# Reordering the first expert queries and moving the table copies in a two-block transformer kernel

**Profile.** One profiled execution on the slowest core, in us unless ns is written; L12 is line 12 of the kernel. 1 busy time (PEld: TensorE's weight loads), 2 busy tenths in 40 slices (PEclk: granted clock), 3 DMA queues, 4 the chain that ended last, 5 costly groups with the idle time before them and its releaser, 6 DMA issues.

```text
span 1661.9 us, 19088 instructions
## 1 busy us (share of the span) xinstructions
PE 1486.2 (89%) x7179; PEld 1081.3 (65%) x7179; DVE 1092.0 (66%) x2004; ACT 667.7 (40%) x1134; POOL 299.0 (18%) x352
## 2 busy tenths in 40 slices
PE   7999999999999999999999999889777877777776
PEld 6888898888888788888899875544333333333332
DVE  5766655677675576666756767655677767766755
ACT  5545443787354455454563533222222222222211
POOL 1000000211000000000010024224443333333330
PEclk9999999999999999999999999999899999999998
DMA  8899999658689799999997799979999999999995
GB/s 280 288 358 360 360 349 359 244 203 283 251 272 304 251 323 356 351 350 296 366 317 247 236 330 371 400 287 371 423 422 421 422 422 422 422 422 422 422 422 217
DMA packets 197894, 566.08 MB, mean 341 GB/s; under 512 B 18725, under 2 KB 112042, under 8 KB 165034
## 3 DMA queue, kind: packets, MB, share of 16 engines
q1 hardware_dynamic: 158128, 293.88, 52.3%
q0 software_dynamic: 36864, 268.45, 39.1%
q10 hardware_dynamic: 2810, 2.52, 0.5%
HBM read 563.77 MB, written 135.27 MB: 421 GB/s over the span
## 4 chain that ended last, share of the span: by engine, by line
PE 53%; DMA 21%; DVE 13%; ACT 6%; issue 4%; DVEq 2%; POOL 1%; SPq 0%; another core or an unknown queue 0%; ACTq 0%; POOLq 0%
PE ps L426 52%; DMA GS<-both_tables,AR 12%; DMA RAW<-both_tables,AR 5%; DVE WL L1826 3%; DMA AR<-both_tables,AR 3%; ACT WH L1293 3%; DVE GS L2577 1%; POOL GS L2740 1%; DMA RAW<-in_w_in_dram 1%; ACT AR L1776 1%; DVEq L2496 1%; DVEq L2409 1%; DVE XX L1882 0%; DVE AR L2091 0%; DVE AR L2112 0%
## 5 line engine op out<-in xcount | busy, mean ns | idle before, releaser
L426 PE MATMUL ps<-XX,WH 128*128 128x256 f32 (+1 forms) x1872 | 465.0, 328 | 9.6 <-DVE XX L1882 5.3
L1826 DVE TENSOR_TENSOR WL<-RAW,WH 128x2048 fp32r<-128x2048 f32 x135 | 309.8, 2294 | 189.0 <-ACT WH L1293 188.5
L426 PE MATMUL ps<-GS,AR 128*128 128x512 f32 x658 | 322.8, 642 | 82.2 <-ACT AR L1776 79.2
L426 PE MATMUL ps<-XX,WL 128*128 128x256 f32 x1288 | 363.3, 282 | 0.0
L426 PEld LDWEIGHTS ps<-XX,WH 128*128 128x128 f32 x1872 | 314.3, 190 | 46.9 <-issue 5.9
L426 PEld LDWEIGHTS ps<-GS,AR 128*128 128x128 f32 x658 | 131.4, 205 | 265.4 <-issue 157.0
L1293 ACT ACTIVATE WH<-RAW 128x2048 fp32r<-128x2048 f32 x129 | 247.1, 1915 | 97.7 <-PE ps L426 79.1
L2577 DVE CUSTOM_DVE_ANT_0 GS<-GS,ps 128x1024 f32<-128x1024 f32 x166 | 202.1, 1217 | 114.8 <-DMA GS<-both_tables,AR 112.9
L426 PEld LDWEIGHTS ps<-XX,WL 128*128 128x128 f32 x1288 | 245.4, 191 | 0.7
L2740 POOL DMA_INDIRECT GS<-both_tables,AR x166 | 159.1, 958 | 277.6 <-PE ps L426 244.8
L1787 ACT ACTIVATE AR<-AR 128x4 f32<-128x4 f32 x64 | 13.2, 207 | 409.1 <-DVE AR L2577 406.2
(11 more groups left out here) (368 smaller groups left out, 1656.6 us busy)
## 6 DMA issues: line engine op xcount, KB each, us to landing
both_tables<-in_peer_u_dram SPq DMA_DIRECT2D x64, 1024.0 KB, 14.1
both_tables<-in_peer_v_dram SPq DMA_DIRECT2D x64, 1024.0 KB, 13.9
RAW<-in_ffn_w_gu_dram SPq DMA_DIRECT2D x44, 1024.0 KB, 10.8
RAW<-in_w_in_dram SPq DMA_DIRECT2D x39, 1024.0 KB, 12.7
RAW<-in_ffn_w_down_dram SPq DMA_DIRECT2D x22, 1024.0 KB, 12.0
RAW<-in_w_out_dram SPq DMA_DIRECT2D x12, 1024.0 KB, 6.6
RAW<-in_xa_wkv_dram SPq DMA_DIRECT2D x8, 1024.0 KB, 5.7
RAW<-in_xa_wq_dram SPq DMA_DIRECT2D x4, 1024.0 KB, 8.7
```

Source lines behind the costliest of these rows:

```text
L426: return nc.tensor.matmul(out_, lhsT, rhs, start=start, stop=stop, skip_group_check=True)
L1826: nc.vector.tensor_tensor(conv(1, k, kt), v, conv(0, k, kt).bitcast(F32), ALU.subtract).then_inc(S["lo"], 1)
```

**Starting point.**

- median of 3 runs: 1663.26 us (1663.14 to 1665.22)
- profiled execution: its own time, its span: 1663.14 us, 1661.9 us
- granted TensorE clock, mean: 0.971
- busy: PE, DVE, ACT, POOL: 1486.2, 1092.0, 667.7, 299.0 us
- DMA: 566.08 MB, mean 341 GB/s
- first and last gather issued: 968.5 us, 1625.7 us
- chain that ended last: PE 53%, DMA 21%, DVE 13%, ACT 6%

**Reference program.**

```python
def peer_layer(h, w_q, keys, u, v):
    q = (h @ w_q).reshape(B, S, PEER_HEADS, 2, PEER_KEY_DIM)          # 8 heads, 2 x 128
    sc = jnp.einsum('bshpd,phnd->bshpn', q, keys).astype(jnp.float32)  # 128 keys
    v1, i1 = lax.top_k(sc[..., 0, :], PEER_TOPK)                       # 16
    v2, i2 = lax.top_k(sc[..., 1, :], PEER_TOPK)
    cand = (v1[..., :, None] + v2[..., None, :]).reshape(B, S, PEER_HEADS, PEER_TOPK * PEER_TOPK)
    cidx = (i1[..., :, None] * PEER_N_KEYS + i2[..., None, :]).reshape(B, S, PEER_HEADS, PEER_TOPK * PEER_TOPK)
    best, pos = lax.top_k(cand, PEER_TOPK)
    idx = jnp.take_along_axis(cidx, pos, axis=-1)
    gates = jax.nn.softmax(best, axis=-1)
    ...
    def expert_block(args):
        ht, it, gt = args
        ue = jnp.take(u, it, axis=0)
        act = jax.nn.gelu(jnp.einsum('tkd,td->tk', ue, ht), approximate=False)
        ve = jnp.take(v, it, axis=0)
        return jnp.einsum('tk,tkd->td', gt * act, ve)
```

**Modification.** There are two parts. The copies start at load 16 instead of 10, there are two behind each of the 23 loads from `MEM` (n = 55) on, and so the last goes out behind load 120 instead of 137. In the PEER layer the queries and scores of heads 0 and 1 for the second token half are made at once at the end of `query()` instead of between the items; the tiles of the other heads come eight items earlier (tile 3 four to eight items earlier); the early spot over `W3` is gone, so that six instead of seven are there at the start; and the items at which the spots under the query weights join the ring (`OPEN`) are new. VectorE evicts the transposed second half inside its first choice of experts and not after item 0.

```diff
-    COPIES, COPY_FROM = 128, 10
+    COPIES, COPY_FROM = 128, 16
...
-    SC = [ar(8704 - 2048 * i, 16, P) for i in range(2)]
+    SC = [ar(8192 - 2048 * i, 16, P) for i in range(2)]
...
-    spots.append(ar(4608, 2 * D))
-    OVER_W3 = len(spots) - 1
...
-    SCHEDULE = [("query", 0), ("tile", (2, 0)), ("tile", (2, 1)), ("items", range(0, 1)), ("turn", 1), ("items", range(1, 4)),
-                ("evict", 2), ("first", 0), ("scores", 2), ("items", range(4, 6)), ("keep", 2), ("evict_first", 0),
-                ("first", 1), ("items", range(6, 8)), ("evict_first", 1), ("items", range(8, 10)), ("score_first", 0),
-                ("score_first", 1), ("items", range(10, 11)), ("keep_first", 0), ("keep_first", 1)]
-    j = 11
-    for i in range(3, 8):
-        t = 12 + 11 * (i - 3)
+    SCHEDULE = [("query", 0), ("tile", (2, 0)), ("tile", (2, 1)), ("items", range(0, 6)), ("evict", 2), ("tile", (3, 0)),
+                ("scores", 2), ("items", range(6, 8)), ("keep", 2), ("tile", (3, 1)), ("items", range(8, 10)), ("evict", 3),
+                ("items", range(10, 11)), ("scores", 3), ("items", range(11, 13)), ("keep", 3)]
+    j = 13
+    for i in range(4, 8):
+        t = 15 + 11 * (i - 4)
         SCHEDULE += [("items", range(j, t)), ("tile", (i, 0)), ("items", range(t, t + 2)), ("tile", (i, 1)),
                      ("items", range(t + 2, t + 4)), ("evict", i), ("items", range(t + 4, t + 5)), ("scores", i),
                      ("items", range(t + 5, t + 7)), ("keep", i)]
...
-    SCORED = {(i, half): (1 + i + 3 * half if i < 2 else 3 if i == 2 else i + 3) for i in range(8) for half in range(2)}
-    OPEN = {s: (0, ("out1", 3 if s in (2, 3) else 2 if s == OVER_W3 else 4)) for s in range(EARLY)}
-    OPEN.update({EARLY + i: (j, ("pq_mm", SCORED[i, 1])) for i, j in enumerate((8, 10, 7, 18, 28, 39, 50, 61))})
+    OPEN = {s: (0, ("out1", 3 if s in (2, 3) else 4)) for s in range(EARLY)}
+    OPEN.update({EARLY + i: (j, ("pq_mm", i + 3)) for i, j in enumerate((6, 8, 12, 16, 22, 33, 44, 55))})
+    SCORED = {(i, half): (1 + i + 2 * half if i < 2 else i + 3) for i in range(8) for half in range(2)}
...
             turn_half(1)
+            for i, w in ((0, w0), (1, w1)):
+                first_query(i, 1, w, b03)
+                scores(i, (1,), b03)
...
+            for i in range(2):
+                first_query(i, 1)
+                act.wait_ge(S["rstd"], 2 * NORM["peer"] + 2)
+                first_scores(i, 1)
...
                         nc.vector.tensor_tensor(xn2[1], H[:, 1, :], GB[:, 0, :], ALU.mult).then_inc(S["xn"], 1)
-            if what == "turn":
-                turn_half(n)
+                turn_half(1)
...
+        copied = 0
         for n in range(4, len(plan)):
             load(n)
-            if COPY_FROM <= n < COPY_FROM + COPIES:
-                copy(n - COPY_FROM)
+            for _ in range(2 if MEM <= n < MEM + 23 else 1 if n >= COPY_FROM else 0):
+                if copied < COPIES:
+                    copy(copied)
+                    copied += 1
```

More of the change, by code:

```diff
@@ L272, in body @@
     xn2 = (JA[:, :], ar(0, D))
-    SC = [ar(8704 - 2048 * i, 16, P) for i in range(2)]
+    SC = [ar(8192 - 2048 * i, 16, P) for i in range(2)]
     def head_rows(i):
         return slice(14 - 2 * i, 16 - 2 * i)
-    at = [10752]
+    at = [10240]
     def a2(*shape):
@@ L1261, in pe_program @@
                 query_tile(*n)
[L1262 to L1265, removed]
             if what == "scores":
@@ L1684, in turn_half @@
                                  ACT.Copy).then_inc(S["xf_act"], 1)
-            if half and i == 0:
-                act.wait_ge(pe.own, pe.nth("psc_mm", SCORED[2, 0]))
         def first_query(i, half):
@@ L1733, in evict @@
             act.wait_ge(pe.own, pe.nth("pq_mm", SCORED[i, 0]))
-            act.wait_ge(pe.own, pe.nth("psc_mm", SCORED[i - 2, 0 if i == 2 else 1]))
+            act.wait_ge(pe.own, pe.nth("psc_mm", SCORED[i - 2, 1]))
             nc.scalar.activation(qp[:, a:a + 2, :], two(bank[at_bank["pq", i, 0]]), ACT.Copy).then_inc(S["pq"], 1)
@@ L1739, in keep @@
             b = bank[at_bank["psc", i, 0]]
-            act.wait_ge(S["rstd"], 2 * NORM["peer"] + 2)
             nc.scalar.activation(SC[0][:, head_rows(i), :], two(b[:, 0:256]), ACT.Copy, scale=rs[:, 0:1])
@@ L1793, in act_program @@
                 evict(n)
[L1794 to L1797, removed]
             if what == "keep":
```

**Predicted.** From about 970 us on the kernel was taken to live by its 256 gathers of 1.05 MB. Net 8 us won in the PEER loop and 2 us charged for copies: 1663 - 8 + 2 = 1657 us, range 1648 to 1669 us.

**Outcome.** The kernel now needs 1.4% more time.

The changed kernel takes 1686.43 us (1685.71 to 1690.91), the kernel before 1663.2 us beside it: 1.0143 times as long, with a 95% interval of 1.0124 to 1.0163, or 23 us slower. The profiled execution has a span of 1684.7 us, a mean granted clock of 0.966 and the same 566.08 MB of transfers at a mean of 336 GB/s.

What follows compares the result with a forecast made beforehand.

Steps and rivals of the forecast that it cites:

- start poorer: PEER loop start: seventh spot gone, half queries ahead of expert rows; three or four rows (about 8 us) fewer by 1030 us.
- win 16 us back at its gates: PEER gathers: some ten instead of seven rows under way at a gate; 16 of 31 us back, net 8 us.
- The reason given: Gathers, 970 to 1160 us: late-opening slots called too early, POOL stands 19.7 and 22.5 us; 31 us of transfer lost.
- The step that failed: Copies' backlog of up to 30 us, mostly covered by four weight buffers; 2 us charged.
- about 70 us in 41 free ones: DMA engines, 340 to 510 us, share 0.76: 22 more copies need some 70 us where 41 are free.
- the prediction's size: DMA time per megabyte from 340 to 510 us: 3.1 us, at 256 GB/s.
- the copies that left the later stage freed nothing: Later stage: copies moved out of it free nothing, as TensorE is busy there.
- The prediction's way to "slower": Copies' backlog reaches weights around 500 us for 8 us, poor start not won back: 1671 us; chance of slower 0.26.

**Why the prediction was wrong.**

**The cause of the 23 us.** The change puts two table copies behind each of 23 weight loads of the stage around the cross-attention, where one stood. These 23 second copies filled the DMA engines there, and the weights arrived late. With the moved copies alone the kernel took 1694.77 us for 1661.85 us, 32.9 us more; with the reordered PEER part alone it took 1650.94 us, 10.9 us less. The sum, +22.0 us, is within 1.2 us of the measured +23.2. The same number of transfer issues with the bytes of before (each copy of the stage cut in two) cost nothing, 0.9994 times the time, so it is the bytes and not the number of issues alone.

**The half that was right: the reordered PEER part.** The prediction said that the loop would start poorer, by about 8 us, win 16 us back at its gates (the items at which a spot under a query weight joins the ring), and come out 8 us ahead. Alone it came out 10.9 us ahead. The start cost less than thought: 273 GB/s for 327 over 40 us, 5 us. The reason given was right too: a spot that is not open yet was called for while other spots lay free, and the gathers, which go out in order, stood behind it for 19.7, 22.5 and 16.2 us. Letting the last four such spots join the ring three items later, with nothing else changed, brought those waits to 8.2, 11.5 and 11.6 us and won 17.9 us. That is more than the PEER part won, so by this run the early queries and the earlier tiles aren't needed for the gain; whether they add anything isn't shown.

**The step that failed: the backlog of copies "is mostly covered by four weight buffers".** The prediction saw that the added copies ask for more transfer time than the stage has, about 70 us in 41 free ones, and put the backlog at up to 30 us. It then took the four weight buffers as a cover and charged 2 us. The copies alone cost 32.9 us: the whole backlog and a little more.

- The backlog was sized about right. Before the change 25 loads and 25 copies went out from 331 to 534 us and took 0.77 x 203 = 156 us of DMA time, 3.1 us each, the prediction's size. That left 47 us free, and 23 more copies ask for 72 us: 25 us too much. With all 23 added a transfer took longer, 3.4 us at the 307 GB/s of the run with the moved copies alone. At that size the 73 transfers ask for 248 us, 45 us more than the 203. The measured 33 us lie between the two.
- The buffers cannot take up what does not end. A load may go out only when the piece four before it has been converted, so the loads run ahead by at most four pieces, once. In the slow part of the stage, with a piece every 8 to 10 us, that did cover: around 468 us the loads went out 13 to 15 us later than before and the kernel was 5 us behind. In the quick part a piece was used every 5.7 us but three transfers stood from one to the next, and the pieces came every 10.3 us. The last `wo` load was issued at 560.4 us for 519.5, 41 us later, and the norm behind the stage came 36.5 us later.
- From about 380 us on the weights stood behind the copies' issues rather than behind the buffers. SyncE waited 43 us for free buffers where it had waited 157 us, while the issue of a copy held it for up to 15 us instead of mostly 0.5 to 0.6.
- Nothing behind the stage gives the time back. From that norm to the first gather it is 401.9 us before and 402.4 us after, and TensorE is busy there nearly without a gap. In this the prediction was right: the copies that left the later stage freed nothing.

The loss shows itself late: at 468 us, with nearly fifteen second copies gone out, the kernel was 5 us behind, and at 567 us 36 us. That looks like a fault of the last eight of the 23 loads. It isn't theirs alone: with second copies behind those eight only, the kernel lost 4.4 us. The fifteen ahead of them took the free time of 331 to 470 us (share 0.70 before), and the last part, with 0.92 of its time taken already, then had to carry its own and what was left over. What the first fifteen cost alone was not measured. The prediction's way to "slower" named this very backlog, but at 8 us.

**Bytes, and partly the queue.** With 21 of the second copies issued from ScalarE's queue the kernel lost 20.9 us instead of 32.9. Most of the loss is therefore independent of the weights standing behind both copies in one queue, and about a third is not. The Trainium skill, "DMA: Bandwidth & Descriptors", section "Issuing engines are not separate DMA queues", says that transfers started by different engines run on the same 16 DMA engines and that spreading them only saves the time to start them. The 20.9 us that stay fit that. The 12 us that go don't look like time to start transfers, as 23 more issues on SyncE's queue cost nothing at the bytes of before; what did change is the rate from 331 to 534 us, 335 GB/s for 307. The section "Queues, rings and completion order" of that page says that an engine takes turns between the queues that have work; by that a weight would no longer wait for both copies ahead of it, which fits the direction, but no run here separates it from the changed times of issue.

**TensorE's clock.** In the starved stretch from 470 to 534 us TensorE was busy for 47 of 64 us and the granted clock was 0.92 on the mean between the levels of 2.4 and 1.2 GHz, where it was 1.00 with 61 us busy before. Whether this adds to the loss wasn't measured apart.

**What to carry to other kernels.**

Free DMA share in a stretch is a budget over time, not a place to put work: count transfers times their measured time against the length of the whole stage. Where the sum was 11 us over, for eight copies, 4 us were lost; where it was 25 us over by the times of before, 33 us were lost: the prefetch buffers gave their depth once, a transfer took 3.4 us for 3.1, and the busy engine behind the stage won nothing back. Look for the loss where the queue has run full and not where the work was added. And where slots are taken in a fixed order, a slot that opens late should join the order no earlier than the slots already free are used up; moving four such points by three items was worth 1.1%.

**What the runs showed of the hardware.**

- Copies from DRAM to DRAM and weight loads on one queue took 3.1 us per megabyte of DMA time before the change, and 3.4 us (307 GB/s) with all 23 second copies. In the stretch from 470 to 534 us with three transfers per weight the rate was 305 to 321 GB/s with all 23 and 350 GB/s with the last eight alone, both at a share over 1.0, while the gathers alone reached 422 GB/s. A full DMA share is thus not a rate; what sets the rate isn't shown.
- With 21 of the copies on a second queue the rate in that stretch was 356 GB/s for 321, at the same full share.
- With a full queue the issue of a 1 MB copy held SyncE for up to 15 us; with a queue that isn't full it mostly took 0.5 to 0.6 us.
- Twenty-three copies of 1 MB cut into 46 of half a megabyte cost nothing measurable (0.9983 to 1.0006).
